# Attention of a two-layer hybrid block as one pipeline over both token tiles, with the norms of its two neighbour branches inside it and a Silu written with tanh

## The edit

Both tiles of a layer go through one loop of eight pairs (plus two steps that end it), so that the scores of tile 1 begin while the last pairs of tile 0 are still being transposed and multiplied. The loop starts as soon as the compressed keys are drained. The matmul of the value blocks and the row sums of recurrence and convolution, with their roots and scalings, move from ahead of the loop to steps inside it. The Silu of the convolution becomes v + v tanh(v) with v half of the normed value, in the same table of functions as the tanh of the gates ahead of it; gains and offsets are halved once a layer and put on by VectorE. The product with the compressed values is drained by ScalarE and weighted later. The ada slices stand behind the scores of a step instead of ahead of them, and the fourth slice of layer 1 goes to its second tile. VectorE's copies of the attention outputs for tile 0 follow the third pair of tile 1.

```diff
@@ -302,6 +303,9 @@
         pT = [arena[:, 512 * i:512 * (i + 1)] for i in range(4)]
         oatt = [hT[:, 2 * t:2 * t + 2, :].rearrange("p a b -> p (a b)") for t in range(TT)]
         otmp = hT[:, 6:8, :].rearrange("p a b -> p (a b)")
+        osum = arena[:, 2048:2560]
+        csq2 = hT[:, 6:8, :]
+        lsq = arena[:, 2304:2816].rearrange("p (a b) -> p a b", a=2)
         scmp = hT[:, 4, 0:NH * NCMP]
         pcT = hT[:, 5, 0:P]
 
...
@@ -357,10 +361,12 @@
         SLICES = {}
         for l in range(L):
             for i in range(4):
-                SLICES[l, 0, 1 + i] = (l, 4 + i // 2, i % 2, l, "ada" + str(8 + i))
+                SLICES[(l, 0, 1 + i) if l < L - 1 or i < 3 else (l, 1, 3)] = (l, 4 + i // 2, i % 2, l, "ada" + str(8 + i))
                 if l < L - 1:
                     SLICES[l, 1, 1 + i] = (l + 1, i // 2, i % 2, l, "next" + str(i))
 
+        ORDER = {(l, t, i): SLICES[l, t, i + 1] for l in range(L) for t in range(TT) for i in range(4)
+                 if (l, t, i + 1) in SLICES}
...
-                b = dve_job("ocmp", l, t)
+                b = act_job("ocmp", l, t)
                 wait_drained("pcT", l, t)
+                if t == 0:
+                    wait_drained("vblk", l)
...
+                def row_sums():
+
+                    b = act_job("lru_rms", l)
+                    pe.wait_ge(q["lru_sq"], n("lru_sq"))
+                    sum_rows(b, lsq, "act_full")
+                    b = act_job("conv_rms", l)
+                    pe.wait_ge(q["conv_sq2"], n("conv_sq2"))
+                    sum_rows(b, csq2, "act_full")
+
...
-                for i in range(NH // 2 + 2):
-                    if i == 0 and t:
+                for i in range(TT * NP + 2):
+                    t, j = divmod(i, NP)
+                    if i < TT * NP:
+                        if j == 0:
+                            compressed_scores(t)
+                        scores(t, j)
+                    if (l, t, j) in ORDER:
+                        modulation(*ORDER[l, t, j])
+                    if t == TT - 1 and j == 0:
                         mod_cols(l, 4)
-                    if 1 <= i <= NH // 2 and (l, t, i) in SLICES:
-                        modulation(*SLICES[l, t, i])
-                    if i < NH // 2:
...
+                    if j == 1 and t < TT:
                         b = act_job("pcT", l, t)
...
+                    if 1 <= i <= TT * NP:
+                        turned_weights(*divmod(i - 1, NP))
+                    if j == 3:
+                        compressed(l, t)
+                    if i == 1:
+                        value_blocks()
+                    if i == 2:
+                        row_sums()
                     if i >= 2:
...
+                        values(*divmod(i - 2, NP))
...
@@ -779,24 +827,9 @@
                                   w2[:, m_, :], start=(m_ == 0), stop=(m_ == 1))
                 last.then_inc(q["dve_full"], 1)
                 mod_cols(l, 3)
-                b = act_job("lru_rms", l)
-                pe.wait_ge(q["lru_sq"], n("lru_sq"))
-                sum_rows(b, thr, "act_full")
-                b = dve_job("vblk", l)
-                wait_drained("vcmp", l)
-                rep = C("rep", NCMP).rearrange("p (a b) -> p a b", a=2)
-                for h in range(NKV):
-                    last = mm(b[0:NH * NCMP, 0:HD], rep[:, h, :], vcmp[:, h, :], start=(h == 0), stop=(h == NKV - 1))
-                last.then_inc(q["dve_full"], 1)
-                b = act_job("conv_rms", l)
-                pe.wait_ge(q["conv_sq2"], n("conv_sq2"))
-                sum_rows(b, csq, "act_full")
                 wait_drained("kcmp", l)
                 wait_drained("kcat", l, 1)
-                wait_drained("vblk", l)
-                for t in range(TT):
-                    attention(l, t)
...
@@ -1074,6 +1107,8 @@
                 last.then_inc(q["lru_at"], 1)
                 A(gates[:, :, :, :].rearrange("p t h j -> p t (h j)"), vwin[:, :, P:], ACT.Tanh, scale=0.5)\
                     .then_inc(q["gate_th"], 1)
+                act.wait_ge(q["conv_ln"], n("conv_ln"))
+                A(csq, cacc[:, :, :], ACT.Tanh).then_inc(q["conv_silu"], 1)
                 modulation(l, 3, 0)
                 act.wait_ge(q["lru_q"], n("lru_q"))
...
-                act.wait_ge(q["conv_ln"], n("conv_ln"))
-                for ct in range(2):
-                    last = A(cacc[:, ct, :], cacc[:, ct, :], ACT.Silu, bias=W(l, "lnb")[:, ct:ct + 1],
-                             scale=W(l, "lng")[:, ct:ct + 1])
-                last.then_inc(q["conv_silu"], 1)
-                b = full()
-                A(lrs, b[:, 0:S], ACT.Sqrt, bias=C("eps"), scale=1.0 / D_LRU).then_inc(q["act_free"], 1)
...
-                for t in range(TT):
-                    w = (t + 1) * P
-                    act.wait_ge(q["cmp_s"], n("cmp_s"))
-                    A(scmp, scmp, ACT.Exp, scale=HD ** -0.5).then_inc(q["cmp_p"], 1)
-                    for i in range(NH // 2 + 1):
-                        if (l, t, i) in SLICES:
...
-                                act.wait_ge(q["pT_read"], h - 3)
-                            evac(pT[h % 4][:, 0:2 * w], 2 * w)
+                for i in range(TT * NH // 2 + 1):
+                    t, j = divmod(i, NH // 2)
+                    if j == 0 and t < TT:
+                        act.wait_ge(q["cmp_s"], n("cmp_s"))
+                        A(scmp, scmp, ACT.Exp, scale=HD ** -0.5).then_inc(q["cmp_p"], 1)
+                    for h in (2 * j, 2 * j + 1) if t < TT else ():
+                        act.wait_ge(q["s_ready"], n("s_ready"))
+                        for ty in range(2):
+                            seg = sp[h % 4][:, ty * S:ty * S + (t + 1) * P]
+                            last = A(seg, seg, ACT.Exp, bias=mx[:, h, 2 + ty:3 + ty],
+                                     accum_out=sums[:, t, 1 + ty, h:h + 1])
+                        last.then_inc(q["p_ready"], 1)
+                    if (l, t, j) in ORDER:
+                        modulation(*ORDER[l, t, j])
+                    if j == 1 and t < TT:
+                        evac(pcT[0:NH * NCMP, :], P, NH * NCMP)
+                    if i >= 1:
+                        t, j = divmod(i - 1, NH // 2)
+                        h = (l * TT + t) * NH + 2 * j
+                        if h >= 4:
+                            act.wait_ge(q["pT_read"], h - 3)
+                        evac(pT[h % 4][:, 0:2 * (t + 1) * P], 2 * (t + 1) * P)
+                    if i == 2:
+                        b = full()
+                        A(lrs, b[:, 0:S], ACT.Sqrt, bias=C("eps"), scale=1.0 / D_LRU).then_inc(q["act_free"], 1)
+                        b = full()
+                        A(crs2, b[:, 0:S], ACT.Sqrt, bias=C("eps"), scale=1.0 / D_CONV).then_inc(q["act_free"], 1)
+                    if i % (NH // 2) == 3:
+                        evac(oatt[i // (NH // 2)])
 
...
-                do(V.tensor_tensor(heads(oatt[t]), heads(b[:, :]), weight(t, 0), ALU.mult), "dve_free")
-
-            def combine(t):
-
-                for j in range(2):
-                    do(V.tensor_tensor(heads(otmp), heads(opsum[j][:, :]), weight(t, 1 + j), ALU.mult),
-                       "o_free" if j else "dve_steps")
-                    do(V.tensor_tensor(oatt[t], oatt[t], otmp, ALU.add))
+
+            def weighted(t):
+
+                do(V.tensor_tensor(heads(otmp), heads(opsum[0][:, :]), weight(t, 1), ALU.mult))
+                do(V.tensor_tensor(heads(osum), heads(opsum[1][:, :]), weight(t, 2), ALU.mult), "o_free")
+
+            def combine(l, t):
+
+                wait_drained("ocmp", l, t)
+                do(V.tensor_tensor(heads(oatt[t]), heads(oatt[t]), weight(t, 0), ALU.mult))
+                do(V.tensor_tensor(oatt[t], oatt[t], otmp, ALU.add))
+                do(V.tensor_tensor(oatt[t], oatt[t], osum, ALU.add))
                 do(V.tensor_tensor_reduce(out=otmp, in0=oatt[t], in1=oatt[t], scale=1.0, scalar=0.0, op0=ALU.mult,
...
@@ -1279,21 +1320,33 @@
                                  "dve_free" if ty else "dve_steps")
                         own("dve_free")
                         do(ts(mx[:, j, 2:4], mx[:, j, 0:2], -1.0, None, ALU.mult), "s_ready")
-                    if i == 0 and t:
-                        coefficients(l, t - 1)
-                    if i == 1:
+
+                for i in range(TT * NP + 1):
+                    t, j = divmod(i, NP)
+                    if i < TT * NP:
+                        if j == 0:
+                            compressed_scores(t)
+                        if t and j == 2:
+                            coefficients(l, t - 1)
+                            weighted(t - 1)
+                        maxima(t, j)
+                    if t == TT - 1 and j == 0:
+                        mod_cols(l, 3)
+                    if j == 1 and t < TT:
                         vec.wait_ge(q["cmp_p"], l * TT + t + 1)
                         do(V.tensor_reduce(sums[:, t, 0, :], sc3, X, ALU.add))
```

(180 more changed lines are left out.)

42 lines of the change are left out of this document (2 added, 40 removed).

## What the kernel has to compute

```python
mod = sc @ ada_w[l] + ada_b[l]                 # six parts: shift, scale, gate for both halves
h = _rmsnorm(x, norm1_g[l]) * (1.0 + sc1) + sh1
p = h @ w_in[l]
y_lru = _rglru(...)                            # conv of 4, gates, scan over tokens, times gelu(gl); 256 wide
y_att = _nsa(...)                              # 8 query heads of 64, 2 kv heads; 512 wide
y_cnv = _conformer_conv(...)                   # 256 wide
y = jnp.concatenate([_rmsnorm(y_lru, gn[:D_LRU]), _rmsnorm(y_att, ...), _rmsnorm(y_cnv, ...)], axis=-1)
x = x + g1 * (y @ w_out[l])
x = x + g2 * _hier_moe(h2, ...)

# inside _nsa, for each block of 128 queries
kcmp, vcmp = compress(kc, ...), compress(vc, ...)      # 15 compressed keys and values a head
o_cmp = softmax(q kcmp) vcmp                           # masked
o_slc = softmax(q ks) vs                               # selected blocks: at 256 tokens all causal ones
o_win = softmax(q kw) vw                               # window of 512: all causal keys
o = g[..., 0:1] * o_cmp + g[..., 1:2] * o_slc + g[..., 2:3] * o_win

# _conformer_conv
v = u[..., :D_CONV] * jax.nn.sigmoid(u[..., D_CONV:])
v = _causal_dwconv(v, dw_w, dw_b)                      # 31 taps
v = _layernorm(v, ln_g, ln_b)
return jax.nn.silu(v)
```

## Baseline

| | |
|---|---|
| time, median of 3 (lowest, highest) | 912.62 us (909.53, 917.81) |
| time of the profiled execution | 909.78 us |
| its span in the profile | 908.0 us |
| TensorE (PE) busy | 820.3 us, 90% |
| VectorE (DVE) busy | 392.0 us, 43% |
| ScalarE (ACT) busy | 232.6 us, 26% |
| DMA | 293.54 MB, mean 323 GB/s |
| chain that ended last | PE 80%, DVE 8%, ACT 6%, SPq 3%, issue 2%, DMA 2% |

### One profiled run, no edit

How to read it: one execution, slowest core, us unless ns; L and a number is a source line. 1 busy time by engine, 2 the same in 40 slices (tenths; PEclk the granted TensorE clock), 3 DMA queues, 4 the chain that set the end, 5 groups by cost and what they waited for, 6 DMA issues and landing times.

```text
span 908.0 us, 14043 instructions
## 1 busy us (share of the span) xinstructions
PE 820.3 (90%) x5680; PEld 431.6 (48%) x5680; DVE 392.0 (43%) x1005; ACT 232.6 (26%) x521; POOL 0.5 (0%) x5
## 2 busy tenths in 40 slices
PE   3699989997999999998879999989799999999975
PEld 0387855544443444343348786554434344334331
DVE  0478455636532323332135845663553233333123
ACT  1421184604121111112031118550412111011103
POOL 0000000000000000000000000000000000000000
PEclk9899999998899999999989999989989999999998
DMA  9999579934499999999996557940449999999991
GB/s 332 387 384 303 186 275 388 407 136 186 177 422 420 421 420 420 421 420 421 411 387 237 202 186 244 405 186 1 185 157 420 422 420 422 420 420 420 419 373 70
DMA packets 77215, 293.54 MB, mean 323 GB/s; under 512 B 4308, under 2 KB 14676, under 8 KB 52568
## 3 DMA queue, kind: packets, MB, share of 16 engines
q1 hardware_dynamic: 76992, 292.01, 81.4%
q10 hardware_dynamic: 152, 0.54, 0.2%
HBM read 291.49 MB, written 1.05 MB: 322 GB/s over the span
## 4 chain that ended last, share of the span: by engine, by line
PE 80%; DVE 8%; ACT 6%; SPq 3%; issue 2%; DMA 2%; DVEq 0%; ACTq 0%
PE bank L595 25%; PE bank L619 13%; PE bank L390 12%; PE bank L817 6%; PE bank L548 4%; PE bank L636 4%; PE bank L436 3%; PE bank L559 2%; PE bank L400 2%; DMA ring<-w_in_in 2%; PE bank L535 2%; PE bank L509 1%; SPq L1738 1%; DVE xn L1274 1%; PE bank L607 1%
## 5 line engine op out<-in xcount | busy, mean ns | idle before, releaser
L595 PE MATMUL bank<-ring,arena 128*32 128x512 f32 x2048 | 226.6, 597 | 2.3 <-DVE arena L1187 2.3
L595 PEld LDWEIGHTS bank<-ring,arena 128*32 128x32 f32 x2048 | 65.8, 110 | 145.9 <-issue 145.6
L619 PE MATMUL bank<-ring,hidT 128*32 128x512 f32 x1024 | 114.9, 601 | 1.4 <-ACT hidT L994 1.4
L390 PE MATMUL bank<-hT,ring 128*128 128x256 f32 x512 | 114.3, 383 | 1.6 <-DMA ring<-w_in_in 1.6
L390 PEld LDWEIGHTS bank<-hT,ring 128*128 128x128 f32 x512 | 97.7, 192 | 20.5 <-issue 5.6
L436 PE MATMUL bank<-ring,scz 128*32 128x512 f32 x384 | 53.8, 684 | 20.1 <-DMA ring<-ada_w_in 20.1
L1335 DVE TENSOR_TENSOR arena<-bank,arena 128x512 f32<-128x512 f32 x16 | 11.1, 692 | 135.2 <-issue 85.8
L619 PEld LDWEIGHTS bank<-ring,hidT 128*32 128x32 f32 x1024 | 32.0, 111 | 71.8 <-issue 68.4
L1341 DVE SCALAR_TENSOR_TENSOR raw<-bank,wslot,grow 128x512 f32<-128x512 f32 x32 | 24.0, 751 | 92.6 <-PE bank L619 92.6
L1357 DVE TENSOR_TENSOR x<-bank,x 128x512 f32<-128x512 f32 x64 | 40.3, 685 | 49.7 <-PE bank L636 49.5
L817 PE MATMUL bank<-ring,yT 128*128 128x512 f32 x128 | 56.1, 593 | 2.0 <-DVE hT L1237 2.0
(11 more groups left out here) (247 smaller groups left out, 863.2 us busy)
## 6 DMA issues: line engine op xcount, KB each, us to landing
ring<-moe_w_gate_in SPq DMA_DIRECT2D x64, 1024.0 KB, 15.5
ring<-moe_w_up_in SPq DMA_DIRECT2D x64, 1024.0 KB, 16.8
ring<-moe_w_down_in SPq DMA_DIRECT2D x64, 1024.0 KB, 15.1
ring<-ada_w_in SPq DMA_DIRECT2D x24, 2048.0 KB, 15.2
ring<-w_in_in SPq DMA_DIRECT2D x8, 2048.0 KB, 19.0
ring<-w_out_in SPq DMA_DIRECT2D x4, 2048.0 KB, 20.1
ring<-cmp_k_w_in SPq DMA_DIRECT2D x2, 2048.0 KB, 16.1
ring<-cmp_v_w_in SPq DMA_DIRECT2D x2, 2048.0 KB, 11.6
```

Of the source, the lines that this page charges most:

```text
L390: last = mm(b[:, at + i * S:at + (i + 1) * S], w[:, k, c0 + i * P:c0 + (i + 1) * P], hT[:, k, :], start=(k == 0), stop=(k == KD - 1))
L595: last = mm(b[o:o + QUAD, :], xg[:, k, o:o + QUAD], w[j][:, (k % 4) * CH:(k % 4 + 1) * CH], start=(k == 0), stop=(k == KD - 1))
L619: last = mm(opsum[h][o:o + QUAD, :], hidT[i % 2][:, at:at + QUAD], w[c][:, j * D + h * CH:j * D + (h + 1) * CH], start=(m == 0 and j == 0) ...
```

## Forecast, written ahead of the run

Bound by what lies between compressed keys and output projection, about 55 us a layer; 9.4 - 5 + 4.5 + 2 = 10.9 us, perhaps 1 or 2 more from the clock, takes 912.6 to 901 us, range 893 to 908.

## Measured

Faster: a run takes 1.2% less time than it did.

The changed kernel takes 902.55 us (median of 4 runs, 902.18 to 903.48) against 911.92 us (median of 4, one run more than in the table above, 909.53 to 917.81): the ratio is 0.9878, 95% interval 0.9845 to 0.9911 (the quotient of the two medians is 0.9897). The profiled execution took 902.85 us, 6.9 less than that of before; its span is 901.1 us.

A forecast was written before the change was run, and what follows sets the result against it.

The forecast's parts named there:

- The earlier start: Lead-in, compressed keys drained to first compressed scores: Silu load, norms, reciprocal and scaling leave the chain, saving 4.7 us per layer, 9.4 in all.
- The row sums and value blocks inside the loop: Attention pipeline: TensorE takes two row sums and the value blocks, lengthening the stage where full; minus 2.5 us in each layer.
- The seam: Second token tile, begun on VectorE only after the first drained: starting early returns 3.5 us in layer 1, 1 in layer 0.
- The reciprocals between maxima and exponentials: VectorE in attention, 1.75 us each: might stall TensorE full length; with table loads some 13 us added, kernel at 915 us.
- the other side: Strongest counter-case: reciprocals and two table loads stall TensorE in both layers, some 13 us added, gain gone, 915 us.
- The table loads of ScalarE: Two loads between maxima and exponentials: might stall TensorE full length in both layers; with reciprocals some 13 us added.
- The wait ahead of the output projection: End of attention, TensorE's wait behind VectorE's product at 615.15: it goes, saving 1 us a layer.
- The seam and the end: Second token tile's earlier start, 4.5 us over both layers, plus the vanished wait behind VectorE's product at attention's end, 2 us.

## Afterwards

### Why the prediction came near in time, and not for its reasons

The prediction gave 901 us with a range of 893 to 908; 902.55 was measured. The main cause of the gain is the loop that runs through both token tiles. With the earlier start undone (norms ahead of attention, Silu as a table function) and this loop kept, the kernel took 901.09 us, and with the same loop parted by tile 907.82 us. So 6.7 us hang on it, or 5.4 by the ratios to the kernel before (0.9874 and 0.9933), since the two stood beside different runs of it. The traces agree: without the two stages of the experts, whose length varies by some us whatever the kernel, the span was 447.4 us before, 438.2 with the change, 437.5 with the start undone and the joint loop kept, and 445.1 with that loop parted. The earlier start of attention, which the prediction had as its largest term, is worth nothing as it was built: undoing it left the time at 901.09 against 902.55 us.

- **The earlier start, put at 4.7 us in each layer.** As a time it was right: from the last gate-row matmuls to the first scores 9.3 us became 4.6 in both layers. As a gain it was wrong. With the start put back where it was, the loop of layer 1 took 39.6 us instead of 48.2, and that of layer 0 45.3 instead of 47.2, 10.5 us in all against the 9.4 of the start.
- **The row sums and value blocks inside the loop, put at 2.5 us in each layer.** Right in size as TensorE's work: the two sums take 1.73 us and the value blocks 0.63 us in the loop. In layer 1 the loop with the scalings better placed is 2.8 us longer than the loop without all of this work (42.4 against 39.6). In layer 0 it is only 0.3 us (45.6 against 45.3), where the prediction had 2.5: the granted clock there was 1.00 with this work and 0.94 without it, and TensorE was busy 45.1 us against 45.3.
- **The seam, put at 3.5 us in layer 1 and 1 us in layer 0.** Mis-sized. Joining the tiles, with nothing else changed, took the loop of layer 1 from 45.7 to 39.6 us and that of layer 0 from 47.5 to 45.3, so 6.1 and 2.2 us. Against the kernel before it is 7.0 and 1.9 us, but that holds also the wait ahead of the output projection, which has a term of its own (below). TensorE's idle time in the loop of layer 1 fell from 5.2 us before to 0.6, and its busy time from 41.4 to 39.0 us as well, at a clock of 0.91 instead of 0.89. In the change itself nothing of this is seen, because the next point takes it.
- **The reciprocals between maxima and exponentials.** The sum had no term for them; they stood only in the sentence on the other side. This is the step that failed. Each scaling (a reciprocal of 1.75 us and 1.01 us of products) runs on VectorE just ahead of what TensorE waits for, 1.5 and 2.2 us in layer 1 and 0.6 and 1.2 us in layer 0. Behind the waits of layer 1 come slow matmuls: four score matmuls take 2.08 instead of 1.13 us. With both scalings one step later the kernel took 896.92 us, so this placement costs 5.6 us (7.4 us by the four windows), and with it mended the earlier start is worth 901.09 - 896.92 = 4.2 us. With the recurrence's scaling alone moved it took 900.14 us, by its ratio to the kernel before (0.9865) not clear of the change (0.9878), so the share of each isn't settled.
- **The table loads of ScalarE, named beside them.** No wait behind them is seen: in layer 1's loop TensorE waited only twice, both times for VectorE, though ScalarE spent 2.6 us on the two loads (below). So half of that other side happened, the reciprocals, and half didn't. Its sum was also high: two reciprocals of 1.75 us and two loads of 1.28 us in each of two layers are 12.1 us, not 13.
- **The wait ahead of the output projection, 1 us in each layer.** Right as a wait: TensorE's idle time before those products fell from 2.0 us in the two layers to 0.0. It is gone also where the loop is parted by tile, so it goes with the compressed product's new drain and later weighting and not with the joint loop. As a gain it isn't seen in full: the two loops of the parted kernel with the old start are together only 0.6 us shorter than before.
- **The Silu by tanh.** It took 1.28 + 1.09 us out of the chain, but with the norms ahead of the loop the kernel takes 900.83 us with tanh and 901.09 us without. With tanh the start of the loop came 0.7 and 0.6 us sooner after the gate rows, and the stages ahead of that were 0.8 and 0.5 us longer; the first scores waited for the reciprocal all the same (1.5 us).

So the number owes its nearness to errors that in part cancelled. The start less what moved into the loop was put at 9.4 - 5 = 4.4 us and gave 9.4 - 10.5 = -1.1. The seam and the end were put at 6.5 us and gave 8.9. The four windows are thus 7.8 us shorter (112.4 to 104.6), and another 1.4 us, in no term of the prediction, came from the other stages outside the experts: 9.2 us against 10.9 predicted. That the total lay within 2 us of the forecast was luck.

ScalarE in the change, where it turns from exponentials to roots and back, layer 1:

```profile
570.07 1.28 ACT L1148 ACT_TABLE_LOAD   x1
571.36 0.47 ACT L1148 ACTIVATE arena<-bank,const 128x256 f32<-128x256 f32 x1
571.74 0.47 ACT L1150 ACTIVATE yT<-bank,const 128x256 f32<-128x256 f32 x1
572.22 1.28 ACT L1133 ACT_TABLE_LOAD   x1
```

The two roots have a load ahead of them and the exponentials behind them another. The Trainium skill, "ScalarE: Activation LUTs", section "Table sets: the hidden batching unit", has exp and tanh in one set and sqrt in another, so that tanh and exp need one load and exp and sqrt two. With that the trace agrees: two loads stand around the roots. The page counts some 2.7 us for each change of set, a drain included; here it is 1.28 us, with the root 0.01 us behind the load, and the measurement decides.

What stays open: the kernel with neither the earlier start nor the joint loop, 907.82 us, still has a ratio of 0.9933 to the kernel before, some 6 us, while its four windows are only 0.6 us shorter and the stage behind attention in layer 0, with the products with `w_out`, about 1 us (49.2 against 50.3). Without the experts' stages its traced span is 2.3 us shorter than before (445.1 against 447.4), of the 9.2 us of the whole change. The rest of the 6 us lies in no stage that the traces show as changed; the traced execution of the kernel before (909.78 us) was among its fastest, so its trace may show less than its median. What remained of the change in that kernel is the compressed product drained by ScalarE, the later weighting and the order of the ada slices; they weren't tried one by one.

### What to carry to other kernels

Work taken off the path ahead of a pipeline must go into a gap of its engine, not to the step where it happens to be ready: ask which instruction stands right behind it in that engine's order and who waits for that one. Here one step made 5.6 us of difference, with the same instructions. And when a change has two parts, undo each alone, and not only the sum: the part that visibly moved its stage by 4.7 us a layer was worth nothing as built, the one that seemed to have moved nothing carried most of the gain.

### What the runs showed of the hardware that was not expected

A short wait of TensorE can cost more than its length. In the changed kernel's layer 1, waits of 3.8 us in the loop go with 44.2 us of busy time; with the scalings placed better, and one wait of 1.7 us and one of 0.3 left, the same 284 or so matmul instructions take 40.1 us. The granted clock of the stretch was 0.86 against 0.96. Not every wait is followed so. Behind those of the changed kernel's layer 0, the matmuls ran at full speed, and the clock of that loop was 1.00 (start us, us, what; idle time before and its releaser in brackets):

```profile
151.24 1.13 PE L514 MATMUL bank<-kcat,raw 64*128 64x512 f32 x4 [0.58 <-DVE hT L1299]
...
166.58 0.66 PE L539 MATMUL bank<-vslc,arena 128*128 128x64 f32 x4 [1.17 <-DVE arena L1273]
```

In the kernel before, a wait of 1.26 us in layer 1 was followed by a score group of 1.13 us and one of 1.38 us by one of 2.08. What decides between the two isn't shown here. The Trainium skill, "TensorE: Matmul & The Clock Gate", section "What's actually happening", says that the array runs at one of two levels, 1.2 or 2.4 GHz. The score groups of tile 1 run from 1.13 us to 2.08; by that rule those between (one of 1.85 us in the kernel before) would be groups during which the level changed.

The experts' stage, about 230 us in each layer with the same matmuls in every kernel here, isn't equally long in every traced execution. The longest and the shortest, both of layer 1, are shown here: the window and its length, the busy time (and instructions) of TensorE's matmuls, its weight loads, VectorE, ScalarE and GpSimd, then the granted clock, the DMA share and GB/s. The changed kernel's first:

```profile
657.00:890.50 233.50, 220.64 (x1785) 87.55 (x1785) 74.27 (x169) 36.56 (x72) 0.00 (x0) 0.97 0.92 379
```

and that of the kernel with neither the earlier start nor the joint loop:

```profile
665.70:893.80 228.10, 215.31 (x1785) 86.42 (x1785) 74.02 (x169) 36.09 (x70) 0.00 (x0) 0.99 0.94 388
```

There are 5.4 us between them, at a clock of 0.97 and 0.99. That is as much as the parts of this change are worth, so one traced execution of each kernel can't settle such a part by its end time; the length of the stage concerned, and medians of several runs, can do more.
